# A two-layer trunk with expert retrieval on one core: moving three attention heads across a segment boundary and spreading the expert rows

### What is the reference?

```python
def one_block(xb):                                   # 128 tokens
    q = (xb @ wq).reshape(n, 8, 2, 128)
    s = jnp.einsum('nhpd,hpkd->nhpk', q, keys_f)
    sv, si = lax.top_k(s, 16)                        # the best keys of both halves
    ...                                              # the 16 best sums of pairs
    gate = jax.nn.softmax(fv, axis=-1)
    ue = jnp.take(u_tab, eidx, axis=0)
    act = jax.nn.gelu(jnp.einsum('nhkd,nd->nhk', ue, xb))
    ve = jnp.take(v_tab, eidx, axis=0)
    return jnp.einsum('nhk,nhkd->nd', gate * act, ve)
```

### Which lines change?

The table `RATES` is changed for layer 0's latent blocks. Block 1's attention is cut after its fifth head: there the rest of segment 0's rows are run and segment 1 starts, so that heads 5 to 7 stand beside segment 1. The rows that a step takes with it become: each of the four `vg` steps of the projections 5 (was 4), each of the four `qkv` steps 5 (was 4), a head of block 0 3 (was 2), a head of block 1 3 (was 4), each of the twelve `out` steps of blocks 1 to 3 2 (was 1), each of their eight score slices 4 (was 2). That is 44 rows more and 8 fewer. Two bare rows now end segment 0 (one before), and 8 end segment 1 (45 before). ScalarE, before it loads the scores of the next segment's first two heads, now waits for the store of that head's scores itself; the wait for all of them further on is kept.

```diff
-RATES = {(0, SMP): {"norm": 1, "vg": 4, "vg_end": 2, "qkv": 4, "attend": (2, 4, 3, 3), "conv_norm": (4, 4), "out": (1, 1),
-                    "norm2": (1, 1), "slice": (2, 2)},
+RATES = {(0, SMP): {"norm": 1, "vg": 5, "vg_end": 2, "qkv": 5, "attend": (3, 3, 3, 3), "conv_norm": (4, 4), "out": (1, 2),
+                    "norm2": (1, 1), "slice": (2, 4)},
...
+LAST_HEAD = 4
...
+            def next_segment(h):
+
+                if h == LAST_HEAD:
+                    rows(ROWS - place[1])
+                    start(1)
...
-            def attend(g, b, beside=lambda h: None):
+            def attend(g, b, beside=lambda h: None, cut=lambda h: None):
...
                     rows(rate(0, g, "attend", b))
+                    cut(h)
...
-            attend(SMP, 1)
-            rows(ROWS - place[1])
-
-            start(1)
+            attend(SMP, 1, cut=next_segment)
             attend(SMP, 2)
             attend(SMP, 3)
...
             def late(seg, i, h):
                 last = isinstance(seg, int) and seg == 9
+                if isinstance(seg, int) and seg < 2 and h >= 6:
+
+                    stored(act, 0, SMP, seg, h - 6)
                 gelu(i - 1, h - 1)
```

More of the change, by code:

```diff
@@ L1382, in even_qkv, with attend @@
                                               box[:, 512:768].rearrange("p (v t) -> p v t", v=2), ACT.Copy), ("qkT", g, b))
-            def attend(g, b):
+            def attend(g, b, cut=lambda h: None):
                 nk = n_keys(g)
@@ L1830, in conv, with attend @@
                         ins.then_inc(S("conv", g), 1)
-            def attend(g, b, q, taps, beside=lambda h: None):
+            def attend(g, b, q, taps, beside=lambda h: None, cut=lambda h: None):
                 nk = n_keys(g)
@@ L1943, in _ @@
             scores(0, SMP, 0)
-            attend(SMP, 1, 1, (0, 10))
-            rows(ROWS - place[1])
-            start(1)
+            attend(SMP, 1, 1, (0, 10), cut=next_segment)
             attend(SMP, 2, 1, (10, 20))
```

### What did one profiled run look like?

How to read it: one execution, slowest core, us unless ns; L and a number is a source line. 1 busy time by engine, 2 the same in 40 slices (tenths; PEclk the granted TensorE clock), 3 DMA queues, 4 the chain that set the end, 5 groups by cost and what they waited for, 6 DMA issues and landing times.

```text
span 4537.0 us, 39717 instructions
## 1 busy us (share of the span) xinstructions
PE 2242.7 (49%) x11298; PEld 1073.8 (24%) x11298; DVE 2700.9 (60%) x6959; ACT 1065.7 (23%) x3546; POOL 2433.9 (54%) x2564
## 2 busy tenths in 40 slices
PE   4668566667633433333563287634773333333333
PEld 3544243335302200000441033512430000000000
DVE  1555848774474576677256553365657676677673
ACT  0122223322221122222122121221232222222221
POOL 0033435543474477677247633375457776777675
PEclk8878686678865766656776688766886555565555
DMA  5777788878799999999899977899999999999998
GB/s 180 246 280 271 242 315 315 310 275 298 265 409 375 385 390 409 409 409 408 297 356 408 409 262 275 305 385 357 368 371 409 409 409 400 404 405 400 405 404 302
DMA packets 576969, 1580.07 MB, mean 348 GB/s; under 512 B 49898, under 2 KB 237258, under 8 KB 576626
## 3 DMA queue, kind: packets, MB, share of 16 engines
q0 software_dynamic: 368640, 1342.34, 76.6%
q1 hardware_dynamic: 185650, 214.79, 14.1%
q10 hardware_dynamic: 22464, 20.46, 1.3%
HBM read 1551.21 MB, written 26.18 MB: 348 GB/s over the span
## 4 chain that ended last, share of the span: by engine, by line
DMA 33%; PE 25%; POOL 12%; DVE 12%; issue 11%; ACT 4%; SPq 2%; POOLq 0%; ACTq 0%; DVEq 0%
DMA v_ring<-in_peer_v_dram,idx_v 13%; PE ps_box L942 10%; POOL v_ring L826 8%; DMA u_ring<-in_peer_u_dram,idx 7%; PE ps_v L887 6%; POOL u_ring L816 5%; DMA w_slots<-in_w_mod_dram 4%; DVE u_ring L1610 4%; PE ps_box L1100 3%; DMA w_slots<-in_peer_keys_dram 3%; DMA w_slots<-in_w_in_odd_dram 2%; DMA w_slots<-in_w_out_odd_dram 1%; DVE HT L1828 1%; PE ps_box L1002 1%; PE ps_box L1019 1%
## 5 line engine op out<-in xcount | busy, mean ns | idle before, releaser
L1610 DVE CUSTOM_DVE_ANT_0 u_ring<-u_ring,h_cur 128x1024 f32<-128x1024 f32 x1280 | 1534.1, 1216 | 652.8 <-DMA u_ring<-in_peer_u_dram,idx 635.2
L816 POOL DMA_INDIRECT u_ring<-in_peer_u_dram,idx x1280 | 1216.7, 951 | 1175.5 <-DVE act_v L1610 627.0
L887 PE MATMUL ps_v<-v_ring,w_diag 128*32 128x512 f32 x5120 | 1030.4, 946 | 1516.6 <-DMA v_ring<-in_peer_v_dram,idx_v 1398.4
L826 POOL DMA_INDIRECT v_ring<-in_peer_v_dram,idx_v x1280 | 1217.1, 951 | 909.1 <-PE ps_v L887 539.4
L887 PEld LDWEIGHTS ps_v<-v_ring,w_diag 128*32 128x32 f32 x5120 | 198.8, 149 | 2261.8 <-issue 1659.4
L942 PE MATMUL ps_box<-HT,w_slots 128*128 128x128 f32 (+2 forms) x1792 | 490.6, 438 | 88.8 <-DMA w_slots<-in_w_in_odd_dram 36.9
L1241 ACT ACTIVATE w_v<-w_tok 32x4 f32<-32x4 f32 x1280 | 265.5, 207 | 821.5 <-DVE w_tok L1668 799.0
L942 PEld LDWEIGHTS ps_box<-HT,w_slots 128*128 128x128 f32 x1792 | 305.1, 217 | 282.7 <-issue 182.5
L1251 ACT ACTIVATE idx_v<-idx 32x4 uint32<-32x4 uint32 x1280 | 265.5, 207 | 248.7 <-PE ps_v L887 233.9
L1100 PE MATMUL ps_box<-w_slots,CAT 128*128 128x256 f32 x640 | 158.3, 411 | 64.4 <-DMA w_slots<-in_w_out_odd_dram 41.2
L1257 ACT ACT_TABLE_LOAD x79 | 101.4, 1283 | 363.3 <-DVE act_v L1610 345.2
(11 more groups left out here) (164 smaller groups left out, 2168.3 us busy)
## 6 DMA issues: line engine op xcount, KB each, us to landing
w_slots<-in_w_mod_dram SPq DMA_DIRECT2D x48, 1024.0 KB, 7.9
w_slots<-in_peer_wq_dram SPq DMA_DIRECT2D x48, 1024.0 KB, 10.2
u_ring<-in_peer_u_dram,idx POOLq DMA_INDIRECT x1280, 12.1
v_ring<-in_peer_v_dram,idx_v POOLq DMA_INDIRECT x1280, 12.1
w_slots<-in_w_in_odd_dram SPq DMA_DIRECT2D x16, 1024.0 KB, 17.0
w_slots<-in_w_in_even_dram SPq DMA_DIRECT2D x14, 1024.0 KB, 9.5
w_slots<-in_w_out_even_dram SPq DMA_DIRECT2D x12, 1024.0 KB, 15.6
w_slots<-in_w_out_odd_dram SPq DMA_DIRECT2D x12, 1024.0 KB, 19.6
```

The costliest lines, as they stand in the source:

```text
L816: pool.indirect_dma_start(out=u_ring[:, k % NU, :], out_offset=None, in_=u_rows, in_offset=bass.IndirectOffsetOnAxis(ap=idx[:, h % 2, k:k ...
L826: pool.indirect_dma_start(out=v_ring[:, k % NV, :], out_offset=None, in_=v_rows, in_offset=bass.IndirectOffsetOnAxis(ap=idx_v[:, h % 2, k: ...
L887: last = nc.tensor.matmul(ps_v[QUARTER * q:QUARTER * q + QUARTER, 512 * half:512 * half + 512], w_diag[:, c % GROUPS, q, :], v_ring[:, (r ...
L1610: nc.vector.tensor_tensor_reduce(u_ring[:, k % NU, :], u_ring[:, k % NU, :], h_cur[:, :], 1.0, 0.0, ALU.mult, ALU.add, act_v[:, h % 2, k:k ...
```

### How long did it take before?

| | before |
|---|---|
| time, median of 3 runs | 4539.96 us (4531.38 to 4540.07) |
| the profiled execution's own time | 4538.85 us |
| its span | 4537.0 us |
| granted TensorE clock, mean | 0.69 of full speed |
| VectorE busy | 2700.9 us (60%) |
| GpSimd busy | 2433.9 us (54%) |
| TensorE matmul busy | 2242.7 us (49%) |
| ScalarE busy | 1065.7 us (23%) |
| bytes moved | 1580.07 MB, 348 GB/s over the span |
| of these by the gathers (queue 0) | 1342.34 MB |

### Did it help?

The changed kernel takes 4463.7 us (median; 4455.72 to 4464.24).

A forecast was written before the change was run, and what follows sets the result against it. Bare rows were taken as bound by full DMA engines (409 GB/s), hosted rows by TensorE or VectorE. Terms: -88 + 2 + 22 + 21 + 5 = -38 us, giving 4502 us, range 4468 to 4530.

The forecast's parts named there:

- 88 less 2 for a bare row more in segment 0: End of segment 1: 37 bare rows leave the path, 81 to 95 us, taken as 88; segment 0's end gives back 2.
- 48 us were charged: Rows returning beside dense work: 22 us in segment 1's w_out and wq stages, 21 in segment 0, 5 for later waits.
- Sixteen rows in segment 0's projections and block 0's heads: Segment 0's projections and block 0's heads: VectorE busy 33 of 40 us, so 16 rows at 1.3 us cost 21 us.
- Sixteen rows in the wq stage: Segment 1's wq stage: 0.8 us of TensorE a row, within 22 us for 28 rows there and in w_out.
- 5 for later waits: Segment 1's denser wq stage: later waits for rows or weights cost 5 us, a guess.
- Twelve rows in the w_out stage: Segment 1's w_out stage: 0.8 us of TensorE a row, within 22 us for 28 rows there and in wq.
- Block 1's heads with 8 rows fewer: Block 1's heads: losing 8 rows gains nothing, since a head's own chain of waits fills that time.
- the forecast's own terms: about 40: Segment 1's denser w_out and wq stages alone, at 0.8 us a row and some waits: 34 to 45 us faster.
- the forecast's terms: none: Cut and segment 0's rows alone: 8 bare rows less net, 18 to 20 us, against 21 us of growth in segment 0.

### Why the change gave twice what was forecast

The main cause of the gain is the one that was forecast: 45 expert rows (one gathered row of `u` and of `v` each) ran with nothing beside them at the end of segment 1, and now 8 do. The stretch from the last store of the scores to segment 2 fell from 102.3 to 18.3 us, 84 us; the forecast took 88 less 2 for a bare row more in segment 0. The rows came back beside dense work, where the DMA engines had idle time: in the wq stage of blocks 1 to 3 their share rose from 0.66 to 1.00. What failed is the price of the rows there: 48 us were charged, and all stages from the projections to that stretch together grew by only 14 (84 less the 69.6 us by which they and the stretch became shorter in all).

- *Sixteen rows in segment 0's projections and block 0's heads, charged 21 us of VectorE.* Right: projections 3.6, qkv steps 3.2, block 0's heads 14.2, together 21.0 us.
- *Sixteen rows in the wq stage, charged 13 us of TensorE and 5 for later waits.* This is the term that was wrong by most: the stage, which makes the scores, got 5.6 us shorter, 23 us less than charged. It has eight slices; each makes two projections (q) and then scores, which pass through PSUM boxes that ScalarE copies out. The main thing missed is an accident of order in the kernel before: ScalarE's row work (gelu and exp with two table loads, or 16 small copies, 3 us each) fell between the copy of a slice's second q box and the copy of its scores, TensorE stood 8.8 us for the box, and its granted clock was 0.94. The change shifts the rows so that this work falls after the first q box, behind which TensorE still has a projection. With one row more ahead of the stage and nothing else the stage of the kernel before went from 124.4 to 108.9 us and the kernel became 13 us faster (ratio 0.9972, 0.9963 to 0.9981). With two rows more ahead of it in the changed kernel the stage went from 118.8 to 138.6 us, TensorE standing 14.7 us for that copy; the kernel came out some 7 us behind the changed one, though their intervals overlap. Some 2.5 of the 15.5 us are not the order: TensorE entered the stage at a granted clock of 0.67 in the kernel before and at 1.00 with the row ahead. The other thing missed is that a row is cheaper there than its mean: with the same good order the stage takes 108.9 us with 16 rows and 118.8 with 32, 0.6 us a row. TensorE was busy 0.48 us a row with the v matmuls, at a granted clock of 1.00, against the 0.8 of a whole-kernel mean at 0.69. Later waits came about as guessed: TensorE waited 3.9 us for the keys of the slices, and not at all for them with 16 rows. The two lines, a group and a wait of TensorE in the changed kernel's stage:

```profile
L888 PE MATMUL ps_v<-v_ring,w_diag 128*32 128x512 f32 x128 | 15.4, 598 | 0.0
PE ps_box L1122 <- DMA w_slots<-in_peer_keys_dram: 3.9, 3, 1.7
```

- *Twelve rows in the w_out stage, charged 10 us.* Too little by itself: with these rows alone the stage grew by 23.6 us, 2.0 a row, and the kernel gained only 8 us (ratio 0.9983). TensorE's busy time grew by 0.86 us a row, as charged; what the charge left out is 10.7 us of waits for VectorE's weight diagonals, of which the kernel before has none there. In the whole change the stage grew by 21.1 us and block 3's heads shrank by 14.3. One search for the best keys fewer falls among those heads (one, two before); the heads shrank as much with the cut and segment 0's rows alone. VectorE was busy 11 us less among them with as many dot products (24), and TensorE's waits for VectorE fell from 28.3 to 19.4 us. No run moved the search by itself. The window of block 3's heads in the kernel before, and with the cut and segment 0's rows alone:

```profile
882.10:981.50 99.40, 55.58 (x253) 30.52 (x254) 82.66 (x208) 28.97 (x94) 50.78 (x51) 0.65 0.92 333
893.60:978.70 85.10, 53.60 (x253) 30.20 (x254) 71.57 (x170) 28.87 (x83) 43.41 (x44) 0.70 0.80 284
```

- *Block 1's heads with 8 rows fewer, counted as nothing, as a head's own waits were said to fill that time.* They took 6.6 us less, 0.8 us for each row taken out.
- *The parts.* Denser w_out and wq stages alone gave 51 us (the forecast's own terms: about 40), the cut with segment 0's rows 20 us (the forecast's terms: none), together 70 of the 75. That they nearly add up proves little, for each part by itself brings the better order of the wq stage, which the whole change can gain only once. In the second part segment 0's hosts cost what was forecast. Of the 34 us by which the charges were too high up to segment 2, the wq stage holds 23, of which the order and the entry at the higher clock are 15.5; block 1's heads hold 7, and the w_out stage with block 3's heads 3.

Left open: in the two profiles 14 us more are gained between segment 2 and the end, where the streams are the same. Over eight kernels that stretch lasted 3221 to 3235 us, short in some with nothing in common that was found, and the changed kernel's profiled run is the fastest of its four by 8 us. It was not settled. The new wait of ScalarE for the stores was in no run by itself.

The Trainium skill, in "Perfetto Trace Analysis", Optimization Strategy, says that a kernel whose most contended engine changes over time may gain by interleaving its regimes; the trace agrees, with 84 us of a DMA-bound stretch put beside stages in which TensorE or VectorE is the busiest. The same page, under Optimizing Scalar/DVE Operations, speaks of ScalarE or VectorE not being saturated but causing bubbles on other engines, and advises breaking up instructions, which no run here tried. The trace agrees that the case occurs: in the kernel before ScalarE is busy 28 of 124.5 us in the wq stage, and TensorE stands 8.8 us for it.

### What carries over to other kernels?

When background work is cut into pieces and dealt out between the steps of a main stream, the order inside one step decides what a piece costs: put an engine's background piece where its consumer has other work left, not between two results of which the second frees a buffer. A stage that is slower than its busy engine should be searched for such meetings before anything is made denser; one row's shift was worth 13 us here. Price hosted work from the same stage at its own clock, and measure each host by itself: the same kind of row cost 0.6 us in one stage and 2.0 us in another.

### What did the hardware show that was not expected?

A stop of TensorE can cost more than its length. In the changed kernel with two rows' shift, after a stop of 3.13 us the granted clock was 0.77 over the next 7.3 us, against 0.99 before and 1.00 after, and the projection that took 5.43 us before the stop took 6.75 us behind it. Not every stop does this. Of the eight stops of 2.7 to 3.1 us in the wq stages of that kernel and of the kernel before, five were followed by projections that took 1.1 to 2.6 us longer than elsewhere, and three by projections at their usual length. A stop of 2.71 us came out both ways within one stage, so the length alone did not decide it:

```profile
1148.84 0.41 PE L1122 MATMUL ps_box<-ident,w_slots 128*128 128x128 f32 x2 [2.71 <-ACT AR L1490]
1149.13 7.12 PE L949 MATMUL ps_box<-HT,w_slots 128*128 128x384 f32 x16
...
1219.37 0.41 PE L1122 MATMUL ps_box<-ident,w_slots 128*128 128x128 f32 x2 [2.71 <-ACT AR L1490]
1219.66 5.43 PE L949 MATMUL ps_box<-HT,w_slots 128*128 128x384 f32 x16
```

In the kernel before, the three stops of 8.8 us in all were followed by 3.7 us of such lengthening. The Trainium skill, in "TensorE: Matmul & The Clock Gate", Part 1, describes a gate that lets the clock down from 2.4 to 1.2 GHz when the engine has been idle. The trace agrees for the five stops, where the engine stood for a copy out of PSUM; the other three show no fall.

A row's price in TensorE goes with the clock as well: in the wq stage with a granted clock of 1.00, the upper of the two levels (2.4 GHz), the v matmuls kept TensorE busy 0.48 us a row and took 598 ns each, against 0.8 us and 946 ns in the mean of the whole kernel, whose granted clock was 0.69.
